# DVE's weights and ACT's diagonals behind the step of mixing in each turn of a two-layer decoder trunk

## The chip, the cores and the metric

The kernel runs on one core of a Trainium2 chip. The metric is the device time of one execution in microseconds (us). Engines are named as in the profile: PE multiplies matrices, DVE and ACT are the vector and the scalar engine, POOL issues the gathers, SP issues the other loads.

## What is computed

Two layers (`DEPTH = 2`) over 256 rows of 1024 numbers, all in float32. Each layer is

```python
h = rms_norm(x, norm_mix); z = h @ w_in
mixed = concatenate([forgetting attention, dilated attention, differential attention, S5 state space])
x = x + mixed @ w_out
x = x + peer(rms_norm(x, norm_ffn), ...)
```

and `peer` is a retrieval of experts. For each row, 8 heads find 16 experts each out of 16384, with a gate for each; then

```python
ug = u_tab[ids]                                  # 128 rows of 1024 numbers for each row
act = gelu(einsum('td,thkd->thk', xc, ug)) * gate
vg = v_tab[ids]                                  # another 128
out = einsum('thk,thkd->td', act, vg)
```

So each row of x needs 128 rows of the table u and 128 of the table v. They are gathered from HBM and make up most of the traffic.

## The kernel before, in words

The 256 rows are two blocks of 128 (a row of x to a partition), and there are two layers, so there are four **passes**, numbered 0 to 3, each one block in one layer. In each pass the retrieval (`PEER`) takes 128 gathers of u and 128 of v, each of 128 rows of 4 KB. They are worked in 32 **turns** of four (`RING_G = 4`, `HALVES = 32`). POOL issues them (lines 1337 to 1352) in the order four of u, four of v, four of u, and so on, into two rings of eight slots. A gather of u into a slot waits until DVE has used the slot's last content two turns back (`dots_done`), one of v until PE has (`v_used`). What waits at POOL holds up all gathers behind it.

A turn i of pass n has four parts:

- **dots** (`take_dots`, lines 1004 and 616): DVE multiplies each of the four gathered tiles of u with h and sums, four instructions of line 1011; ACT then takes the gelu of the four sums (line 623).
- **weigh** (`weigh`, lines 1014 and 626): DVE waits for the gelu and multiplies it with the gates (line 1020, a tile of 128x4). ACT then makes four diagonal matrices of 128x128 out of the four columns of weights (line 632).
- **a step of mixing**: while pass n is at its retrieval, the engines work at the first part of pass n+1, the projection, the attention heads, the S5 scan, the output projection, the queries and the scores. It is cut into 32 steps, one for each turn (`mix` in `plan_steps`): steps 0 to 5 the projection, 6 to 19 the heads and the S5 scan, 20 to 23 the output projection, 24 the second norm, 25 to 28 queries and scores, 29 to 31 the last searches for the best keys. Some searches of the own pass (`own`, in turns 0 to 5) stand ahead of them. Pass 3 has no mixing, only its own searches in turns 0 to 5.
- **rows of v** (`add_rows`, line 1302): PE multiplies each of the four diagonals with its gathered tile of v and adds up in PSUM, 16 instructions of line 1315. For each tile it waits for the gather of v and for its diagonal (`diag_ready`).

The order of all this is one list, written by `plan_steps` (lines 190 to 212). Every engine walks the same list (`walk`, line 352) and issues, in that order, its own share of each entry. PE, DVE and ACT each run their instructions in that order, so whatever stands in the list ahead of an entry is issued ahead of it on that engine, and a wait holds up all behind it. PE has no share in "weigh", DVE and ACT have none in "rows of v", and POOL and SP do not walk the list. Within a step of mixing the engines hand work to each other: in turn 9, for instance, PE computes logits (line 1177), DVE takes their maximum (line 860) and turns back the S5 input (lines 820 and 821), and ACT takes the exponentials (line 568).

Passes 0 and 2 carry the mixing of the second block of rows, whose attention sees 256 keys; pass 1 carries that of the first block of layer two, which sees 128.

At the end of a pass DVE adds the sum in PSUM to x (`gathered`, line 1023), behind the first weigh of the next pass.

Of the kernel before, what the change touches and what calls it, by code (L numbers as in the profile page):

```python
# [127 lines left out]
def plan_steps():  # L128

    project = [[f"project {k}", f"project {k + 1}"] for k in range(0, KC, 2)]  # L130
    start = [["rows 0", "square 0"], ["mean 0", "project 0", "project 1"], ["project 2"], ["project 3", "project 4"],
             ["project 5"], ["row", "project 6", "project 7", "z"]]
    middle = [["s5 in", "lam", "qk sums"],
              ["bu", "qk scale 0"],
              ["keys 0", "turn back 0"],
              ["logits 0", "softmax 0", "turn back 1"],
# [8 lines left out]
              ["heads 3", "gate rows"],  # L145
              ["glu", "mixed rows 0"],
              ["out 0", "gated"],
              ["mixed rows 1", "out 1"],
              ["out 2"],
              ["out 3"],  # L150
              ["rows 1", "square 1", "gain"],
              ["query 0", "mean 1"]]
    search = [["score 0", "query 1", "best 0"], ["score 1", "query 2", "best 1"], ["score 2", "query 3", "pairs 0"],
              ["score 3", "ids 0"], ["best 2"], ["best 3"]]
    tail = [["pairs 1"], ["ids 1"], ["pairs 2"], ["ids 2"], ["pairs 3"], ["ids 3"]]
    mix = start + middle + search
    assert len(mix) <= HALVES
    plan = []

    def do(names, n):  # L160
        for name in names:
            word = name.rsplit(" ", 1)
            if word[-1].isdigit():
                plan.append((word[0], n, int(word[1])))
            else:
                plan.append((name, n, 0))

    first = [["lines", "steps 0", "rows 0", "square 0", "phases 0", "mean 0", "tables 0"],
             ["columns 0", "columns 1", "columns 2", "columns 3", "z 0"],
             ["columns 4", "s5 in", "qk sums 1", "turned 0", "row", "columns 5", "bu", "qk scale 2", "lam"],  # L170
             ["keys 0", "columns 6", "turn back 0"],
# [6 lines left out]
             ["keys 2", "heads 2", "logits 6", "co sums"]] + middle[10:14] + \  # L178
        [["out 0", "gated", "steps 1", "phases 1"], ["mixed rows 1", "out 1", "out 2", "out 3", "rows 1", "square 1", "gain"],
         ["tables 1", "query 0", "turned 1", "mean 1"],  # L180
         ["score 0", "best 0", "pairs 0", "query 1", "score 1", "ids 0", "query 2", "score 2", "query 3", "score 3"]]
    for names in first:
        do(names, 0)

    inner = [["best 1"], ["rows 0", "square 0", "best 2"], ["mean 0", "best 3"],
# [3 lines left out]
    for n in range(PASSES):  # L190
        if n == 0:
            own = [[name for name in names if name.split()[0] in ("best", "pairs", "ids")] for names in inner]
            mixing = [[name for name in names if name.split()[0] not in ("best", "pairs", "ids")] for names in inner] + middle + search
        else:
            own = tail
            mixing = mix if n + 1 < PASSES else []
        assert len(mixing) <= HALVES
        for i in range(HALVES):
            plan.append(("dots", n, i))
            plan.append(("weigh", n, i))  # L200
            if i == 0 and n:
                plan.append(("gathered", n - 1, 0))
            if i == 0:
                plan.append(("rows of v", n, i))
            if i < len(own):
                do(own[i], n)
            if i < len(mixing):
                do(mixing[i], n + 1)
            if i:
                plan.append(("rows of v", n, i))  # L210
    plan.append(("gathered", PASSES - 1, 0))
    return plan

def trunk(nc, x_in, w_in, w_out, row_in, gain_ffn, s5_in, glu_w, peer_wq, keys_t, table_u, table_v,
          rel_bias, const_in, bucket_in, out):
    ctx = ExitStack()
    with ctx:
# [128 lines left out]
        def o_at(g):  # L347
            return ps[:, 3, 0:256] if g == 1 else ps[:, 7, 256:512]

        plan = plan_steps()  # L350

        def walk(steps):
# [1097 lines left out]
```

## Time and profile before

| | us |
|---|---|
| median of 3 runs | 1757.97 (1753.53 to 1762.16) |
| the profiled execution, its own time | 1762.91 |
| its span, first to last instruction | 1761.1 |
| mean granted clock of PE | 0.922 of full |
| PE busy (matmuls) | 1477.7 |
| DVE busy | 1128.0 |
| ACT busy | 455.9 |
| POOL busy | 1128.3 |
| data moved by DMA | 645.19 MB, 366 GB/s over the span |

A row of the timeline gives the start, the duration, the engine, the line, the operation, and in brackets how long the engine stood idle before it and who ended that. "issue" means that the profile shows no event that ended the wait, "remote" that the semaphore rose at a time at which no recorded instruction ended. PE's ends are modelled and its instructions overlap, so that the next start is the better mark for the end of a group. In a row of windows the columns are the stretch, its length, the busy time of each engine with the number of instructions, the granted clock, the busy share of the DMA engines and the rate in GB/s.

### The profile page before, as it was taken

The numbers are of one execution on the slowest core, as the hardware profiler recorded it, in microseconds if no ns is written. First come the engines' busy times: TensorE is split into PE (matmuls) and PEld (weight loads), VectorE is DVE, ScalarE is ACT, GpSimd is POOL, SyncE is SP. The second block draws the span as 40 slices with busy tenths as digits, with TensorE's granted clock in tenths as the row PEclk, the third lists the DMA queues.
The fourth block names the chain that finished last, engine by engine and source line by source line (L and its number), as shares of the span: only waits on it lengthen the run. The fifth ranks groups of instructions, "written<-read, shape, count | busy, mean of one in ns | idle before, by whom it ended". The sixth has DMA issues, their size and how long they took to land.

```text
span 1761.1 us, 15802 instructions
## 1 busy us (share of the span) xinstructions
PE 1477.7 (84%) x4750; PEld 790.2 (45%) x4750; DVE 1128.0 (64%) x2756; ACT 455.9 (26%) x1110; POOL 1128.3 (64%) x1038
## 2 busy tenths in 40 slices
PE   7797898979988798887998699888998777767677
PEld 4566344544364344443465245454456333322222
DVE  5746878675467787774446787864546995444443
ACT  3331224342111214342122133433221122111111
POOL 1003647777765657677776667777775777677774
PEclk9878998989999999998999899999999988898889
DMA  9535999999999999999999999999999999999997
GB/s 369 191 120 196 416 410 386 358 337 375 396 403 412 414 410 409 409 337 360 393 403 410 411 412 409 390 354 367 370 397 404 346 359 364 361 366 381 369 372 308
DMA packets 178899, 645.19 MB, mean 366 GB/s; under 512 B 18042, under 2 KB 18554, under 8 KB 174976
## 3 DMA queue, kind: packets, MB, share of 16 engines
q0 software_dynamic: 148576, 539.58, 79.4%
q1 hardware_dynamic: 30240, 104.62, 15.1%
q8 instruction: 39, 0.64, 0.1%
q14 instruction: 44, 0.36, 0.1%
HBM read 641.48 MB, written 4.21 MB: 367 GB/s over the span
## 4 chain that ended last, share of the span: by engine, by line
PE 27%; POOL 26%; DMA 17%; issue 12%; DVE 9%; another core or an unknown queue 8%; ACT 1%; SPq 0%; POOLq 0%; DVEq 0%; ACTq 0%
PE ps L1315 15%; POOL ring_v L1351 13%; POOL ring_u L1346 13%; DMA ring_u<-table_u,ids 9%; PE ps L1289 4%; DMA ring_v<-table_v,ids 4%; DVE ring_u L1011 3%; PE ps L1109 3%; DMA W<-peer_wq 2%; PE ps L1272 1%; DMA toep<-lines 1%; DMA bias<-toep 0%; PE ps L1299 0%; PE ps L1177 0%
## 5 line engine op out<-in xcount | busy, mean ns | idle before, releaser
L1315 PE MATMUL ps<-ring_v,diag 128*128 128x512 f32 x2048 | 987.3, 637 | 199.5 <-ACT diag L632 99.1
L1011 DVE CUSTOM_DVE_ANT_0 ring_u<-ring_u,h 128x1024 f32<-128x1024 f32 x512 | 613.4, 1224 | 336.2 <-DMA ring_u<-table_u,ids 225.2
L1351 POOL DMA_INDIRECT ring_v<-table_v,ids x512 | 563.6, 1101 | 302.7 <-PE ps L1315 143.0
L1346 POOL DMA_INDIRECT ring_u<-table_u,ids x512 | 558.4, 1091 | 287.3 <-issue 154.2
L1315 PEld LDWEIGHTS ps<-ring_v,diag 128*128 128x128 f32 x2048 | 409.0, 205 | 729.0 <-issue 679.7
L623 ACT ACTIVATE acts<-dots,small 128x4 f32<-128x4 f32 x128 | 38.0, 297 | 915.1 <-DVE dots L1011 696.5
L632 ACT ACTIVATE diag<-cst,weights 128x128 f32<-128x128 f32 x512 | 163.5, 390 | 29.3 <-DVE weights L1020 19.9
L1289 PE MATMUL ps<-hT,W 128*128 128x128 f32 x896 | 107.1, 278 | 13.4 <-issue 7.3
L1289 PEld LDWEIGHTS ps<-hT,W 128*128 128x128 f32 x896 | 104.2, 194 | 16.7 <-issue 16.4
L1109 PE MATMUL ps<-W,hT 128*128 128x512 f32 (+2 forms) x288 | 107.2, 529 | 3.6 <-issue 3.6
L1109 PEld LDWEIGHTS ps<-W,hT 128*128 128x128 f32 x288 | 55.1, 192 | 58.2 <-issue 56.3
L1272 PE MATMUL ps<-W,hT 128*128 128x512 f32 x128 | 59.5, 611 | 0.8 <-DVE hT L925 0.8
L1020 DVE TENSOR_TENSOR weights<-acts,gates 128x4 f32<-128x4 f32 x128 | 20.8, 163 | 57.3 <-ACT acts L623 43.8
L623 ACT ACT_TABLE_LOAD x41 | 52.6, 1283 | 1.3 <-issue 0.6
L608 ACT ACTIVATE W<-ps 128x512 f32<-128x512 f32 x16 | 9.6, 597 | 132.7 <-PE ps L1289 77.5
L1011 DVE DVE_READ_ACCUMULATOR2_ANT dots<- 128x1 f32 x512 | 42.1, 82 | 0.0
L860 DVE TENSOR_REDUCE small<-ps 128x4 f32<-128x512 f32 (+1 forms) x16 | 15.3, 956 | 39.4 <-remote 19.5
L1272 PEld LDWEIGHTS ps<-W,hT 128*128 128x128 f32 x128 | 24.7, 196 | 30.8 <-issue 29.6
L568 ACT ACTIVATE W<-ps,small 128x128 f32<-128x128 f32 (+1 forms) x64 | 26.1, 419 | 34.6 <-DVE small L861 26.3
L1177 PE MATMUL ps<-W 128*128 128x256 f32 (+1 forms) x128 | 33.0, 341 | 0.2 <-DMA bias<-toep 0.2
L1224 PE MATMUL ps<-zkv,W 128*128 128x64 f32 x144 | 21.7, 296 | 7.4 <-issue 6.0
L1224 PEld LDWEIGHTS ps<-zkv,W 128*128 128x128 f32 x144 | 21.6, 219 | 12.8 <-issue 12.8
(270 smaller groups left out, 1134.8 us busy)
## 6 DMA issues: line engine op xcount, KB each, us to landing
W<-w_in SPq DMA_DIRECT2D x24, 1282.0 KB
W<-peer_wq SPq DMA_DIRECT2D x14, 2048.0 KB
W<-w_out SPq DMA_DIRECT2D x4, 4096.0 KB
ring_u<-table_u,ids POOLq DMA_INDIRECT x512
ring_v<-table_v,ids POOLq DMA_INDIRECT x512
W<-w_in SPq DMA_DIRECT2D x4, 1024.0 KB, 10.7
ring_u<-peer_wq SPq DMA_DIRECT2D x2, 2048.0 KB, 17.0
W<-keys_t SPq DMA_DIRECT2D x4, 1024.0 KB
```

The costliest lines, as they stand in the source:

```text
L568: a.activation(pbuf[:, i, 0:nk], lg[:, i * nk:(i + 1) * nk], ACT.Exp, bias=small[:, 72 + i:73 + i], accum_out=small[:, 80 + i:81 + i]).the ...
L623: a.activation(acts[:, g * RING_G:(g + 1) * RING_G], dots[:, g * RING_G:(g + 1) * RING_G], ACT.Gelu_apprx_tanh, scale=ffn_rstd[n % NB]).th ...
L632: a.activation(diag[:, s, :], ident, ACT.Copy, scale=weights[:, s:s + 1]).then_inc(diag_ready, 1)
L1011: v.tensor_tensor_reduce(ring_u[:, s, :], ring_u[:, s, :], h[:, b, :], 1.0, 0.0, ALU.mult, ALU.add, dots[:, s:s + 1]).then_inc(dots_done, 1)
L1109: mm = pe.matmul(ps[:, 2 + i, 0:c1 - c0], hT[:, k, :], win[:, slot, c0:c1], start=(k == 0), stop=(k == KC - 1))
L1177: pe.matmul(dst, q, k, start=True, stop=False)
L1224: mm = pe.matmul(o_at(g)[:, i * HD:(i + 1) * HD], pT[:, i * (b + 1) + s, :], zkv[:, s, v0 + i * HD:v0 + (i + 1) * HD], start=(s == 0), sto ...
L1272: mm = pe.matmul(ps[:, 2 + c, :], hT[:, k, :], wout_v[:, k, c * 512:(c + 1) * 512], start=(k == 0), stop=(k == KC - 1))
L1289: mm = pe.matmul(ps[:, 6 + q % 2, i * P:(i + 1) * P], wq_at(n, q)[:, k, i * P:(i + 1) * P], hT[:, k, :], start=(k == 0), stop=(k == KC - 1))
L1315: mm = pe.matmul(ps[:, c, :], diag[:, s, :], ring_v[:, s, c * 512:(c + 1) * 512], start=(k == 0), stop=(k == SLOTS - 1), skip_group_check= ...
L1346: gp.indirect_dma_start(ring_u[:, k % RING, :], None, table_u, bass.IndirectOffsetOnAxis(ap=ids[:, b, k:k + 1], axis=0)).then_inc(u_in[k % ...
L1351: gp.indirect_dma_start(ring_v[:, k % RING, :], None, table_v, bass.IndirectOffsetOnAxis(ap=ids[:, b, k:k + 1], axis=0)).then_inc(v_in[k % ...
```

## The change

In the list of `plan_steps`, "weigh" keeps its place only in turn 0 of each pass. In the turns 1 to 31 it comes behind the own searches and the step of mixing, right ahead of "rows of v".

```diff
@@ -197,7 +197,8 @@
         assert len(mixing) <= HALVES
         for i in range(HALVES):
             plan.append(("dots", n, i))
-            plan.append(("weigh", n, i))
+            if i == 0:
+                plan.append(("weigh", n, i))
             if i == 0 and n:
                 plan.append(("gathered", n - 1, 0))
             if i == 0:
@@ -207,6 +208,7 @@
             if i < len(mixing):
                 do(mixing[i], n + 1)
             if i:
+                plan.append(("weigh", n, i))
                 plan.append(("rows of v", n, i))
     plan.append(("gathered", PASSES - 1, 0))
     return plan
```

## Rows read from the trace of the kernel before

**Rows 1.** The page: the span, and PE's costliest group.
```profile
span 1761.1 us, 15802 instructions
...
L1315 PE MATMUL ps<-ring_v,diag 128*128 128x512 f32 x2048 | 987.3, 637 | 199.5 <-ACT diag L632 99.1
```
**Rows 2.** Waits over the span: who waited for whom, in total, times, longest.
```profile
POOL ring_v L1351 <- PE ps L1315: 143.0, 109, 6.8
...
DVE weights L1020 <- ACT acts L623: 43.8, 91, 6.7
```
**Rows 3.** Windows of passes 1 and 2 (PE, PEld, DVE, ACT, POOL busy).
```profile
586.00:995.00 409.00, 350.89 (x1156) 186.05 (x1156) 271.85 (x670) 110.92 (x276) 283.94 (x257) 0.94 1.01 394
995.00:1395.00 400.00, 363.38 (x1214) 199.83 (x1214) 272.75 (x660) 115.82 (x277) 281.25 (x252) 0.94 1.00 385
```
**Rows 4.** Timeline of PE in pass 2, turns 6, 8, 9, 11 and 20.
```profile
1080.86 7.03 PE L1315 MATMUL ps<-ring_v,diag 128*128 128x512 f32 x16
...
1104.10 9.68 PE L1315 MATMUL ps<-ring_v,diag 128*128 128x512 f32 x16 [5.10 <-issue]
...
1117.06 7.03 PE L1315 MATMUL ps<-ring_v,diag 128*128 128x512 f32 x16
...
1137.06 7.11 PE L1315 MATMUL ps<-ring_v,diag 128*128 128x512 f32 x16 [1.56 <-ACT diag L632]
...
1246.30 4.03 PE L1315 MATMUL ps<-ring_v,diag 128*128 128x512 f32 x9
```
**Rows 5.** Window of turns 9 to 20 of pass 2, all instructions.
```profile
1111.00:1246.30 135.30, 120.87 (x416) 69.55 (x415) 89.31 (x173) 49.61 (x121) 103.02 (x89) 0.95 0.96 360
```
**Rows 6.** The same window, the rows of v alone (line 1315; PE and PEld).
```profile
1111.00:1246.30 135.30, 83.50 (x184) 35.03 (x183) 0.95 0.96 360
```
**Rows 7.** Timeline of DVE in pass 2: turns 9, 11, 13, 14.
```profile
1119.73 1.22 DVE L821 TENSOR_TENSOR W<-W 128x1024 f32<-128x1024 f32 x1
...
1136.32 0.16 DVE L1020 TENSOR_TENSOR weights<-acts,gates 128x4 f32<-128x4 f32 x1 [0.36 <-ACT acts L623]
...
1164.12 1.23 DVE L860 TENSOR_REDUCE small<-ps 128x4 f32<-128x1024 f32 x1 [8.01 <-remote]
...
1167.95 1.23 DVE L846 TENSOR_TENSOR W<-W 128x1024 f32<-128x1024 f32 x1
...
1178.49 0.29 DVE L892 COPY h<-ps 128x128 f32<-128x128 f32 x1 [4.01 <-remote]
...
1181.30 1.22 DVE L850 TENSOR_TENSOR W<-W 128x1024 f32<-128x1024 f32 x1
```
**Rows 8.** Timeline of ACT in pass 2: turns 6, 11 and 28.
```profile
1087.07 0.23 ACT L558 ACTIVATE small<-small 128x32 f32<-128x32 f32 x1
...
1136.52 1.28 ACT L632 ACTIVATE diag<-cst,weights 128x128 f32<-128x128 f32 x4 [0.23 <-DVE weights L1020]
1137.70 0.57 ACT L578 ACTIVATE W<-ps 128x512 f32<-128x512 f32 x1
...
1142.52 0.21 ACT L568 ACTIVATION_READ_ACCUMULATOR W<-ps,small 128x1 f32 x1
...
1361.33 0.60 ACT L608 ACTIVATE W<-ps 128x512 f32<-128x512 f32 x1 [10.25 <-PE ps L1289]
```
**Rows 9.** Timeline of PE in pass 3: two groups of rows of v.
```profile
1420.67 7.11 PE L1315 MATMUL ps<-ring_v,diag 128*128 128x512 f32 x16 [2.71 <-ACT diag L632]
1430.92 10.10 PE L1315 MATMUL ps<-ring_v,diag 128*128 128x512 f32 x16 [3.14 <-ACT diag L632]
```
**Rows 10.** Timeline of DVE at the end of pass 2, turn 30 and turn 31's first.
```profile
1373.97 0.16 DVE L1020 TENSOR_TENSOR weights<-acts,gates 128x4 f32<-128x4 f32 x1 [0.36 <-ACT acts L623]
...
1379.45 1.22 DVE L1011 CUSTOM_DVE_ANT_0 ring_u<-ring_u,h 128x1024 f32<-128x1024 f32 x1
```
**Rows 11.** Timeline of POOL in pass 2: first gather of v of turns 11 and 30.
```profile
1124.48 1.99 POOL L1351 DMA_INDIRECT ring_v<-table_v,ids  x1 [0.30 <-issue]
...
1363.28 1.20 POOL L1351 DMA_INDIRECT ring_v<-table_v,ids  x1 [1.75 <-PE ps L1315]
```

## The prediction, made before the changed kernel was built or run

> **What bounds the kernel now.** I went from the page to the waits, then to windows of the passes, and last to the timelines of PE, DVE and ACT in single turns. The page shows PE's rows of v as the costliest group: 987.3 us busy in a span of 1761.1, with 199.5 us of idle time before it [rows 1]. The waits show that POOL's gathers of v waited 143.0 us for PE to free slots, and that DVE waited 43.8 us for the gelu ahead of its weights [rows 2]. In the passes with mixing the DMA engines are fully busy (shares 1.01 and 1.00), and PE is busy for 351 us of 409 and 363 of 400 [rows 3]. So the gathers and PE share the bound, and neither has much to spare. A turn in which both run well lasts about 10.3 us: rows of v of turn 8 begin at 1104.10 and of turn 20 at 1246.30, 142.2 us for 12 turns or 11.85 each [rows 4], stalls included (below).
>
> What keeps PE that busy is the present order. The diagonals are made before the step of mixing, so PE ends its part of the step and goes right on with rows of v. In turn 9 the logits end and rows of v begin at 1117.06 [rows 4], while DVE and ACT do their part of that step beneath them: DVE is done at 1120.95, 3.9 us later [rows 7]. The 7 us of rows of v cover DVE's and ACT's share of nearly every step.
>
> **What the change does, part by part.** It adds and removes no instruction. It moves 1 of DVE and 4 of ACT in each of the turns 1 to 31. No DMA is in a moved step, and POOL's and SP's own orders stay.
>
> *What it may give.* DVE needn't wait for the gelu, since its mixing stands between: at most the 43.8 us of [rows 2]. Three of four passes have mixing, so 33 us. It counts only where DVE ends the turn, in about a quarter of the turns (the searches, by the plan): 8 us. ACT's mixing also starts up to 1.28 us sooner, the four diagonals [rows 8]; that is contained in the chains below, which start from PE's end.
>
> *What it costs.* Rows of v of turn i need diagonals that now stand behind DVE's and ACT's whole step i, and where this needs PE's step i the three follow one another: PE's step, the tail on DVE or ACT, weights and first diagonal, rows of v. The hand-over is 0.7 us, from DVE's weights at 1136.32 to PE at 1137.06 [rows 4, 7]. Behind the waiting PE stands its next step, so DVE and ACT get theirs later too: the loss doesn't overlap.
>
> I work out turns 9 to 20 of pass 2. Rows of v take 6.9 us a turn at the full clock (7.03 less the overlap with the next), 12 times: 82.4 us. PE's steps there are all its work less the rows of v: 120.87 - 83.50 = 37.4 us [rows 5, 6]. Tails: 3.9 us in turn 9, where the step's DVE part ends at 1120.95 [rows 7]. In turn 11 ACT works from 1137.70 to 1142.73, 5.0 us [rows 8], of which 0.7 can lie beside PE's step: 4.3. In turn 13 DVE works from 1164.12 to 1169.2: 5.1. In turn 14 from 1178.49 to 1182.5: 4.0 [rows 7]. With four hand-overs that is 20.1. Turns 10 and 20 have no tail. For the other six (12 and 15 to 19) I bound it: not less than the hand-over, 4 us together, and not more than half the mean of the four, 2.2 each or 13; I take 9, as their DVE and ACT parts are single short instructions in most. Sum: 82.4 + 37.4 + 20.1 + 9 = 149 us, against 142.2 now: +7.
>
> Two things come on top. **Stalls:** in turn 13 PE's logits ended by its record near 1161, but DVE got them only at 1164.12 after 8.01 us of idle time, released by no recorded instruction, and in turn 14 there is another such wait of 4.01 us [rows 7]. 12 turns of 10.4 us would be 125, so the stalls are about 17 of the 142.2. What they are the trace doesn't show. If they stay whole, the new chain is 17 longer; if they come from the full DMA engines and go, nothing is added. I take 9, the middle, with both ends for the range. [...]
>
> So turns 9 to 20 of a 256-key pass cost 7 + 9 + 7 = 23 us (7 to 36). There are two, passes 0 and 2. Pass 1 has 12.5 us less PE work [rows 3] in about the same length, as its attention is over 128 keys; I take 23 - 12 = 11. Together 57 us.
>
> *Turns 1 to 8.* Here PE's projection is longer than DVE's searches of the own pass, so what is late is mostly covered. Turn 6 is not: its rows of v began at 1080.86 and ACT's step ended at 1087.30 [rows 4, 8], 7 us late with the hand-over. Part is given back, since rows of v of turn 8 waited 5.10 us anyway [rows 4]. I take 5 us in passes 1 and 2, and 10 in pass 0, whose own searches lie there whole: 20 us (8 to 35).
>
> *Turns 23 to 31.* In the four query turns ACT's diagonals wait for its copy of the queries, which starts at 1361.33 when PE is done and takes 0.60 [rows 8]: with the hand-over 1.4 us, 5.6 a pass, of which about 2 fall into waits for the queries' weights. Turns 23 and 24 (x plus projection; norm) have tails of 1 to 3 us: 4 a pass. In the last searches DVE works 5.5 us between weights and the next dots [rows 10]; rows of v come that much later, and I take 4 us a pass, since there the gathers are tied to PE: POOL's v of turn 30 starts at 1363.28, right when turn 28's rows of v free the slot, while the v of turn 11 starts 7.4 us behind the start of turn 9's rows, 5.7 behind its first free slot [rows 4, 11]. Together 12 a pass, 36 us (20 to 50). Those 5.7 us are the only cover in the middle, and it is used up once; a lateness that adds up turn by turn isn't covered.
>
> Pass 3 has searches in five turns and no mixing: no cost, since each gather there is slower than the chain.
>
> Sum: 57 + 20 + 36 - 8 = 105 us. On the profiled execution's 1762.9 us that is 1868; it lies 5 us above the median of the runs, so I give 1863.
>
> **Rivals.** (1) *The gathers hide it.* The DMA engines are at 1.00, and a turn may be as long as its 4.2 MB need whatever PE does. For it: rows 3. Against it: 12 turns of gathers fill 125 us and the chain alone is 149. Time: 1758. Chance 0.05. [...] (2) *Faster.* DVE ends more turns than I think: the gelu waits go (33 us), and PE's waits are for gathers, not diagonals. It decides if the tails lie beneath waits for v that PE has anyway, in turns 9 to 20 above all. Time: 1758 - 33 = 1725. Chance 0.04. (3) *Half as slow.* Stalls and clock add nothing and the middle costs 7 + 7 + 0, with 8 and 20 elsewhere: 14 + 8 + 20 - 8 = 34, so 1792; chance 0.17. (4) *Much slower.* Stalls stay whole, each gap halves the clock, and lateness reaches POOL and so DVE's dots: 2 x 36 + 24 + 35 + 50 = 181, so 1939; chance 0.14. That the change does nothing is excluded where DVE's step waits for PE, as the lists are walked in order.
>
> **How the numbers follow.** The forecast has 0.60. The range runs from 1795, rival 3, to 1930, near rival 4. A measurement of this kernel can tell about 0.5% (9 us) from no change. Slower by more: 0.60 + 0.17 + 0.14 = 0.91; faster by more: 0.04; within: 0.05.
>
> **What would show it.** In the profile after, PE's idle time before line 1315, 199.5 now, grows to 300 or more, released by ACT's diagonals. Turns 9 to 20 of pass 2 take some 165 us in place of 142, with the DMA share there below 0.9. DVE's wait for the gelu falls below 15 us. The granted clock falls below 0.92. PE's busy time grows only by the clock. It is wrong if the DMA share stays at 1.00 in the middle, if turns 9 to 20 keep their length, or if the loss lies in the query turns alone.

## The result, and the profile after

The changed kernel takes 1877.97 us (median of 10 runs, 1855.81 to 1891.51), the kernel before beside it 1758.0 (10 runs, 1752.36 to 1763.18): a ratio of 1.066, with a 95% interval of 1.0621 to 1.0699. The profiled execution of the kernel after took 1874.93 us, with a mean granted clock of 0.902 (before 0.922). Lines stand two higher than before: 1315 is 1317, 1011 is 1013, 1020 is 1022, 632 is 634. In the runs further down lines stand up to four higher than before.

From the page of the kernel after: the span, PE's costliest group, ACT's diagonals, and the chain that ended last by engine.

```profile
span 1873.1 us, 15802 instructions
...
PE 50%; issue 14%; DVE 11%; POOL 10%; DMA 8%; ACT 4%; another core or an unknown queue 3%; POOLq 0%; SPq 0%; ACTq 0%; DVEq 0%
...
L1317 PE MATMUL ps<-ring_v,diag 128*128 128x512 f32 x2048 | 1015.1, 653 | 334.2 <-ACT diag L634 186.9
...
L634 ACT ACTIVATE diag<-cst,weights 128x128 f32<-128x128 f32 x512 | 163.2, 391 | 222.6 <-DVE weights L1022 141.1
```

From the waits of the kernel after:

```profile
POOL ring_v L1353 <- PE ps L1317: 350.5, 216, 12.4
...
PE ps L1317 <- ACT diag L634: 186.9, 62, 10.7
...
DVE weights L1022 <- ACT acts L625: 6.9, 15, 1.7
```

Of the 112 us between the two spans, PE's idle time ahead of the rows of v holds 135 (334.2 against 199.5 [rows 1]) and their longer busy time 28 (1015.1 against 987.3); PE's other waits shrank in return, so that all its busy time grew by 17.6 us (1477.7 to 1495.3) and all its idle time by 94. POOL's waits for slots of v grew from 143.0 to 350.5 us [rows 2]: the gathers now wait for PE. DVE's wait for the gelu fell from 43.8 to 6.9 [rows 2].

I cut both traces where the rows of v of turns 8, 20 and 31 begin, and so from pass to pass ("up to turn 8" starts at turn 31 of the pass before). What each stretch gained, passes 0, 1 and 2 in turn:

| stretch | passes 0, 1, 2 | sum | predicted |
|---|---|---|---|
| up to turn 8 | 9.4, 0.4, 5.7 | 15.5 | 20 |
| turns 8 to 20 | 24.4, 11.8, 25.1 | 61 | 57 |
| turns 20 to 31 | 9.1, 17.0, 8.2 | 34 | 36 |
| pass 3 | | 3 | 0 |

Pass 0's first stretch starts at the start of the span; its turn 0 began 5.6 us earlier in the kernel after, and from there on it grew by 15 us. One execution of each kernel stands behind this table, and the old order scatters between executions: in turns 8 to 20, which runs 2 and 3 below leave as they were, the three passes together took 420 us here, 415 in run 2 and 430 in run 3, and a single pass differed by up to 14 us. So the sums of the table are good to some 10 us, and the medians of runs 1 to 3 are the firmer evidence of where the loss lies.

The middle of pass 2, by windows from rows of v to rows of v (turn 8 to turn 20). The kernel before:

```profile
1104.10:1246.30 142.20, 127.77 (x425) 72.46 (x426) 95.06 (x179) 52.40 (x129) 106.78 (x93) 0.93 0.96 362
```

and the kernel after, first the same turns, then its stretch that answers to [rows 5], then the rows of v alone in that, which answer to [rows 6]:

```profile
1181.90:1349.20 167.30, 133.94 (x425) 74.22 (x426) 86.03 (x170) 50.05 (x124) 101.70 (x94) 0.89 0.83 297
...
1187.00:1349.20 162.20, 128.85 (x414) 71.85 (x413) 85.93 (x168) 47.84 (x119) 97.97 (x90) 0.88 0.82 294
...
1187.00:1349.20 162.20, 92.33 (x182) 38.03 (x181) 0.88 0.82 294
```

Of the 25 us, PE's busy time took 6.2 (133.94 less 127.77) and its idle time 19.0 (167.3 - 133.9 = 33.4 against 142.2 - 127.8 = 14.4). Where the idle time lies, the timeline of PE shows: rows of v of turns 9, 11, 13 and 14 of pass 2.

```profile
1203.21 9.38 PE L1317 MATMUL ps<-ring_v,diag 128*128 128x512 f32 x16 [10.74 <-ACT diag L634]
...
1229.05 10.12 PE L1317 MATMUL ps<-ring_v,diag 128*128 128x512 f32 x16 [5.04 <-ACT diag L634]
...
1262.28 8.87 PE L1317 MATMUL ps<-ring_v,diag 128*128 128x512 f32 x16 [5.76 <-ACT diag L634]
...
1278.24 9.42 PE L1317 MATMUL ps<-ring_v,diag 128*128 128x512 f32 x16 [4.72 <-ACT diag L634]
```

Turns 11, 13 and 14 wait 5.04, 5.76 and 4.72 us: the tails of 4.3, 5.1 and 4.0 plus the hand-over of 0.7 that the prediction had. The rows of v behind each of the four gaps take 8.87 to 10.12 us and not 7.03; the granted clock over these four rows was 0.75, 0.70, 0.80 and 0.75. Turn 9 waits 6 us more than its 3.9 + 0.7. Its DVE instructions:

```profile
1198.74 1.23 DVE L862 TENSOR_REDUCE small<-ps 128x4 f32<-128x1024 f32 x1 [16.74 <-remote]
...
1201.22 1.22 DVE L823 TENSOR_TENSOR W<-W 128x1024 f32<-128x1024 f32 x1
1202.47 0.16 DVE L1022 TENSOR_TENSOR weights<-acts,gates 128x4 f32<-128x4 f32 x1
```

The tail itself, from 1198.74 to PE's 1203.21, is 4.5 us. PE's last logits had ended by its record at 1192.5 (the last pair began at 1191.88 and took 0.59), 6 us before DVE got them. It is one of the waits that no recorded instruction ends, and the changed order puts it in front of the diagonals.

### The profile page after: what moved, and what is told of

It is laid out like the page before. It is cut to its first block, busy times and chain, and to the rows that moved or that the text cites. A ratio compares the mean times of both kernels' runs of the same rounds, so it can differ in the third digit from the quotient of the medians.

```text
span 1873.1 us, 15802 instructions
## 1 busy us (share of the span) xinstructions
PE 1495.3 (80%) x4750; PEld 794.5 (42%) x4750; DVE 1126.2 (60%) x2756; ACT 453.6 (24%) x1110; POOL 1098.2 (59%) x1038
## 4 chain that ended last, share of the span: by engine, by line
PE 50%; issue 14%; DVE 11%; POOL 10%; DMA 8%; ACT 4%; another core or an unknown queue 3%; POOLq 0%; SPq 0%; ACTq 0%; DVEq 0%
PE ps L1317 34%; POOL ring_u L1348 5%; POOL ring_v L1353 5%; PE ps L1291 4%; DMA ring_u<-table_u,ids 4%; DVE ring_u L1013 3%; DMA ring_v<-table_v,ids 3%; PE ps L1111 3%; PE ps L1274 2%; ACT diag L634 1%; PE ps L1226 1%; DVE small L862 1%; PE ps L1096 1%; PE ps L1179 1%
## 5 line engine op out<-in xcount | busy, mean ns | idle before, releaser
L1317 PE MATMUL ps<-ring_v,diag 128*128 128x512 f32 x2048 | 1015.1, 653 | 334.2 <-ACT diag L634 186.9
L1353 POOL DMA_INDIRECT ring_v<-table_v,ids x512 | 542.5, 1060 | 459.3 <-PE ps L1317 350.5
L1317 PEld LDWEIGHTS ps<-ring_v,diag 128*128 128x128 f32 x2048 | 420.4, 210 | 883.9 <-issue 870.6
L1013 DVE CUSTOM_DVE_ANT_0 ring_u<-ring_u,h 128x1024 f32<-128x1024 f32 x512 | 611.5, 1224 | 291.0 <-DMA ring_u<-table_u,ids 218.2
L1348 POOL DMA_INDIRECT ring_u<-table_u,ids x512 | 549.4, 1073 | 270.9 <-issue 155.7
L1291 PE MATMUL ps<-hT,W 128*128 128x128 f32 x896 | 103.3, 275 | 0.5 <-issue 0.4
L940 DVE MAX8 W<-ps 128x8 f32<-128x128 f32 x64 | 14.2, 284 | 53.1 <-PE ps L1301 53.1
## 6 DMA issues: line engine op xcount, KB each, us to landing
W<-w_in SPq DMA_DIRECT2D x4, 1024.0 KB, 11.1
ring_u<-peer_wq SPq DMA_DIRECT2D x2, 2048.0 KB, 17.3
```

The costliest lines, as they stand in the source:

```text
L1013: v.tensor_tensor_reduce(ring_u[:, s, :], ring_u[:, s, :], h[:, b, :], 1.0, 0.0, ALU.mult, ALU.add, dots[:, s:s + 1]).then_inc(dots_done, 1)
L1291: mm = pe.matmul(ps[:, 6 + q % 2, i * P:(i + 1) * P], wq_at(n, q)[:, k, i * P:(i + 1) * P], hT[:, k, :], start=(k == 0), stop=(k == KC - 1))
L1317: mm = pe.matmul(ps[:, c, :], diag[:, s, :], ring_v[:, s, c * 512:(c + 1) * 512], start=(k == 0), stop=(k == SLOTS - 1), skip_group_check= ...
L1348: gp.indirect_dma_start(ring_u[:, k % RING, :], None, table_u, bass.IndirectOffsetOnAxis(ap=ids[:, b, k:k + 1], axis=0)).then_inc(u_in[k % ...
L1353: gp.indirect_dma_start(ring_v[:, k % RING, :], None, table_v, bass.IndirectOffsetOnAxis(ap=ids[:, b, k:k + 1], axis=0)).then_inc(v_in[k % ...
```

## Experiments

Ratios are to the kernel before on the same chip, with 95% intervals; us of gain or loss are mostly the ratio less one, times 1758. In the short diffs `behind` is true where "weigh" stands behind the step.

**1 to 3: where the loss lies.** Each run changes only some turns:

```diff
+            behind = i in range(6, 21)     # 1;  2: range(21, 32);  3: range(1, 6)
+            if not behind:
+                plan.append(("weigh", n, i))
...
+            if behind:
+                plan.append(("weigh", n, i))
```

> Weigh stands behind the step of mixing in turns 6 to 20 alone, and ahead of it elsewhere. Theory A (in each turn PE's step, the tail on DVE or ACT, the diagonal and rows of v follow one another, and each turn pays for itself): these turns carry 61 us of the middle and some 5 of turns 6 to 8, so +65 us on the kernel before, 1823 us (1805 to 1840). Theory B (the loss comes when late rows of v make the gathers of v late in every turn, so that it takes all turns together): less than half of the whole 120, under 1805.

> Weigh stands behind the step in turns 21 to 31 alone. Theory A: the 34 us by which these turns grew in the profile after, 1792 us (1780 to 1805). Theory B: under 1775. If the late searches of turns 29 to 31 cost nothing by themselves, 1785 or less.

> Weigh stands behind own searches and projection in turns 1 to 5 alone, in all four passes. Theory A: 5 to 15 us, 1768 us, since the projection covers DVE's searches except in pass 0. Theory B: within 5 us of the kernel before. The three parts together should give the whole 120 us by theory A, and clearly less by theory B.

Turns 6 to 20: 1830.82 us, 1.0366 (1.031 to 1.0422). Turns 21 to 31: 1803.25, 1.0207 (1.0155 to 1.0258). Turns 1 to 5: 1776.53, 1.0052 (1.0014 to 1.0089). These are 64, 36 and 9 us, as theory A had them. Their sum, 6.25%, is the 6.6% of the whole within the intervals. So the three parts add up, as far as this can tell: the intervals of the three together leave room for some 15 us either way. The loss isn't in the query turns alone.

**4: the four long tails.** "Weigh" is behind in turns 9, 11, 13 and 14 only.

```diff
+            behind = i in (9, 11, 13, 14)
```

> Weigh stands behind the step in turns 9, 11, 13 and 14 alone, the four with tails of 4 to 5 us. Theory A: chain 82.4 + 37.4 + 20.1 = 140 us for turns 9 to 20, with stalls and clock some 156 against 142, so +14 in passes 0 and 2 and +5 in pass 1: 1791 us (1775 to 1805). If single late turns are taken up by the slack of the ring (5.7 us), theory B: under 1768.

1799.27 us, 1.0166 (1.0105 to 1.0226), 29 us, near the 33 expected. Turns 8 to 20 became 20.7, 4.0 and 27.0 us longer in the three passes, 52 together where the change itself has 61. Turns 20 to 31 are 6.2 us shorter than before in pass 0 and 6.5 in pass 2, but also 6.7 longer in pass 1, and run 3, which changes none of them either, has -7.0, +6.5 and -2.5 there: whether anything comes back is not shown.

**5: ACT's diagonals alone.** DVE's weights keep their place ahead of the step, ACT's diagonals go behind.

```diff
-            if i == 0:
-                plan.append(("weigh", n, i))
+            plan.append(("weights of v", n, i))    # DVE alone
+            if i == 0:
+                plan.append(("diagonals", n, i))   # ACT alone
...
-                plan.append(("weigh", n, i))
+                plan.append(("diagonals", n, i))
```

> DVE's weights stay ahead of the step of mixing in all turns, ACT's four diagonals alone stand behind it in turns 1 to 31. Theory A1 (the diagonals wait for whichever of the two engines ends its step last): steps that only DVE does (own searches, last searches, turn 12) cost nothing now, and turns 13 and 14 cost 2 to 3 us less; some 75 us remain, 1838 us (1820 to 1855). Theory A2 (the loss is DVE's weights being late, ACT would be ready in time): within 15 us of the kernel before.

1832.63 us, 1.0474 (1.0403 to 1.0544). ACT's part alone brings some 83 us of the 116. The other 1.9% (give or take 0.8), about 33 us, is what DVE's part adds. So the move of DVE's weights is a loss too and not a gain, although its wait for the gelu nearly goes away. In the traces it lies in turns 20 to 31, which were 157.5, 160.0 and 147.1 us long in the change and 141.2, 144.2 and 136.4 here (before: 148.4, 143.0, 138.9), and in the middle, where the change took 20 us more; turns 1 to 8 took 20 less. In turns 29 to 31 DVE has the searches between gelu and weights.

**6: the turns without a tail.** Here only those turns are changed in which DVE and ACT wait for nothing of PE's step.

```diff
+            behind = i in (2, 3, 4, 10, 20, 21, 22)
```

> Weigh stands behind the step in turns 2, 3, 4, 10, 20, 21 and 22 alone, whose steps have no work on DVE or ACT that waits for PE. Theory A: no chain, so no loss, and DVE saves its wait for the gelu, 0.45 us in 21 turns at most: within 0.5% of the kernel before, 0 to 8 us faster if at all. If a late place costs by itself, 7 of 31 turns of 120 us: 27 us slower.

1781.67 us, 1.0141 (1.0101 to 1.0181). I had expected no change or a gain: a miss. In the trace, turn 10 is 7 to 16 us longer in the three passes (17.7 to 25.6 us, where the kernel before and runs 2 and 3 have 9.2 to 12.9) and turn 21 3 to 8, 54 us together, where the whole trace is only 19 longer. Its cause is taken up by runs 11 and 12.

**7 and 8: half the bytes of each gather.** From the third turn on the gathers fetch rows of 2 KB in place of 4 KB, into half of each slot (`half_u` and `half_v` are the tables seen as twice as many rows of 2 KB, so the same numbers fetch other content, the rest of a slot stays stale, and DVE's product is written to half a slot). Run 7 does this to the kernel before, run 8 to the one after.

```diff
-    gp.indirect_dma_start(ring_u[:, k % RING, :], None, table_u, ...
+    wide = D if m < 2 else D // 2
+    gp.indirect_dma_start(ring_u[:, k % RING, 0:wide], None, table_u if m < 2 else half_u, ...   # v alike
```

> The kernel before with gathers of half the bytes: each row of u and v brings 2 KB from the third turn on, and the other half of the slot keeps what it had (the output leaves that part out); DVE writes its products as bfloat16 into the slot. The work of PE, DVE and ACT is the same. The gathers then bound no turn: pass 3 falls from 11.3 to some 7 us a turn (-130 us) and the other passes come near PE's own time (-100 us): 1530 us (1480 to 1600).

> The changed kernel with the same half gathers. Theory A (a chain of PE, DVE or ACT, diagonal, PE that needs no gather): only pass 3 and few other turns get faster, 1720 us (1680 to 1760), and the difference to the kernel before with half gathers grows from 120 to 150 us or more. Theory B (the loss is late gathers): the difference shrinks below 80 us.

Run 7: 1732.76 us, 0.9872 (0.9845 to 0.9899), where I had expected about 1530. Run 8: 1849.65, 1.0547 (1.051 to 1.0585). Both are misses, the largest here: run 8 was expected near 1720, and the distance at 150 us or more (theory A) or below 80 (theory B). Turns 8 to 20 of pass 2 and then pass 3 (from turn 31 to turn 31) in windows of run 7:

```profile
1066.00:1202.30 136.30, 126.68 (x426) 72.10 (x425) 94.12 (x177) 50.99 (x126) 104.57 (x94) 0.95 0.63 181
...
1345.30:1709.30 364.00, 262.24 (x513) 107.78 (x513) 198.27 (x427) 59.14 (x170) 286.77 (x254) 0.88 0.64 184
```

The DMA engines are at 0.64 with 184 GB/s, and pass 3 is as long as before (364.0; before 362.3 with a share of 0.96 and 368 GB/s). So in pass 3 the bytes weren't what bound it. What stays the same is the number of gathers that POOL issues. The timeline of POOL in run 7:

```profile
1503.63 0.95 POOL L1353 DMA_INDIRECT ring_v<-table_v,ids  x1 [0.30 <-issue]
1504.88 0.94 POOL L1348 DMA_INDIRECT ring_u<-table_u,ids  x1 [0.30 <-issue]
...
1508.63 0.95 POOL L1348 DMA_INDIRECT ring_u<-table_u,ids  x1 [0.30 <-issue]
1509.88 1.97 POOL L1353 DMA_INDIRECT ring_v<-table_v,ids  x1 [0.30 <-issue]
```

Each is busy for 0.94 us or more with 0.30 between, the mean in pass 3 being 286.77 / 254 = 1.13. Busy and gaps together fill 286.8 + 254 x 0.30 = 363 of the 364 us, at a DMA share of 0.64. So pass 3 of this run is bound on POOL's issue and not on the DMA engines. In the kernel before POOL's issue fills 265.2 + 252 x 0.30 = 341 of pass 3's 362.3 us. The distance between runs 7 and 8 is 117 us, as between the two kernels: the loss of the change doesn't hang on the bytes. It didn't grow as theory A had it, because run 7 gained so little.

**9 and 10: fewer gathers.** One gather in four is left out, in the kernel before (run 9) and after (run 10); the fourth dot of a turn is then h times h and the fourth row of v a stale one.

```diff
     for k in range(RING_G * i, RING_G * (i + 1)):
+        if m >= 2 and k % RING_G == 3:
+            continue
```

> The kernel before, with one gather in four of u and of v left out from the third turn on (the rows of the table that these slots should hold are not fetched, so the fourth dot of each turn is h times h and the fourth row of v is a stale one; DVE, ACT and PE run the same instructions). Halving the bytes of each gather had not shortened the turns, so theory F: the floor of a turn is POOL's issue, 1.24 us for each of 8 gathers, 9.9 us. With 6 gathers it is 7.4 us: pass 3, 362 us now, falls to some 300 (26 turns without searches, 2.4 us less each), the passes with mixing gain some 15 us each where PE isn't the bound, and the whole is near 1650 us. Rival G: the floor is something else that halving the bytes didn't touch (DVE's chain from dots to rows of v, or the time from a gather's issue to its landing): pass 3 stays over 345 us and the whole over 1725.

> The changed kernel with the same gathers left out (one in four of u and of v, from the third turn on). If the loss of the change is the chain of PE's step, DVE's and ACT's part, the diagonals and the rows of v, then it doesn't need the gathers: pass 3 falls as in the run beside it, the passes with mixing keep their length, and the distance between this run and that one is as large as the 120 us between the kernels after and before, or larger, up to 160, since the kernel before gains more where the gathers held it: near 1785 us. If part of the loss came through POOL (slots of v freed late, and gathers behind them), the distance shrinks below 100.

Run 9: 1540.64 us, 0.8715 (0.8667 to 0.8763). Run 10: 1752.12, 0.9918 (0.9889 to 0.9947). Run 9 was expected near 1650 us and run 10 near 1785. Theory F is right in its direction, and pass 3 has the length that it gave (292.0 against "some 300"; run 10: 295.2), but the passes with mixing gained 36 to 64 us each and not 15. The distance between the two is 0.1203 of 1758, 211 us, and not 120 to 160. A gather left out takes its bytes and the wait for its landing along, too; that it isn't the bytes, run 7 shows, and that it isn't the time to landing, only POOL's full track in pass 3 of run 7 speaks for. The middle of pass 2 (turns 8 to 20) of run 9:

```profile
983.70:1108.60 124.90, 121.64 (x424) 69.98 (x425) 96.47 (x182) 52.17 (x129) 87.58 (x73) 0.99 0.88 313
```

and of run 10:

```profile
1143.00:1303.10 160.10, 133.41 (x425) 73.94 (x426) 89.03 (x174) 50.36 (x125) 73.09 (x73) 0.90 0.70 238
```

This is the cleanest pair of the study. With the gathers out of the way the old order runs at PE's own pace (121.6 busy of 124.9 us, clock 0.99), and the new order needs 160.1: 12 us more of PE by the clock, 23 more of idle time. With all gathers the new order takes 167.3 in pass 2, and in pass 0 160.5 against 160.4. Rows of v of turns 9, 11, 13, 14 and 16 in run 10:

```profile
1158.08 8.80 PE L1319 MATMUL ps<-ring_v,diag 128*128 128x512 f32 x16 [4.51 <-ACT diag L634]
...
1183.33 10.15 PE L1319 MATMUL ps<-ring_v,diag 128*128 128x512 f32 x16 [5.04 <-ACT diag L634]
...
1216.59 8.89 PE L1319 MATMUL ps<-ring_v,diag 128*128 128x512 f32 x16 [5.76 <-ACT diag L634]
...
1232.57 9.43 PE L1319 MATMUL ps<-ring_v,diag 128*128 128x512 f32 x16 [4.72 <-ACT diag L634]
...
1258.76 9.98 PE L1319 MATMUL ps<-ring_v,diag 128*128 128x512 f32 x16 [2.16 <-ACT diag L634]
```

The waits of turns 11, 13 and 14 are those of the kernel after to the hundredth, and turn 9 is back at 4.51. The chain from PE's step over the tail to the diagonals sets them; thinning the gathers changed none of the three.

**11: the complement of run 6.** The seven turns without a tail keep the old order, all others change.

```diff
+            behind = i in (1, 5, 6, 7, 8, 9, *range(11, 20), *range(23, 32))
```

> The complement of the run with the seven turns 2, 3, 4, 10, 20, 21 and 22 alone: here just those keep their weights and diagonals ahead of the step, and turns 1, 5 to 9, 11 to 19 and 23 to 31 have them behind. That run lost 1.4%, which I hadn't expected. Theory H: those turns cost only because DVE, whose dots wait for gathers, wasn't ahead of PE in them, while in the whole change the late turns around them put DVE ahead; then this run loses as much as the whole change, 6.2 to 6.7%, so 1866 to 1875 us. Theory I: the cost of a turn adds up whatever its neighbours do; then it is the whole less 1.4, 5.2%, 1848 us.

1891.84 us, 1.0711 (1.0652 to 1.077). It loses as much as the whole change; theory I's 1.052 is outside the interval. So those seven turns cost 1.4% alone and, within the intervals, nothing in company. The traces agree: turns 20 to 22 last 10.4, 10.5 and 10.3 us in pass 2 of the kernel after, as before, and turn 10 lasts 12.1, 10.7 and 12.7 us there against 17.7 to 25.6 in run 6. In turn 10 of pass 2 of the kernel after DVE's weights stand at 1212.39, 3.5 us before PE is ready for them at 1215.89. That DVE is ahead because the late turns around it hold PE back fits this, but it was not tried by itself.

**12: turn 10 alone.**

```diff
+            behind = i in (10,)
```

> The kernel before with weights and diagonals behind the step in turn 10 alone, whose step is DVE's (differ 0 and the scan, 5.2 us) with nothing that waits for PE in that turn. My prediction gave it no cost. In the run with seven such turns, turn 10 was 7 to 16 us longer in three passes while neighbours gave part of it back. Theory H: DVE begins this step only when the gathers have let it do the dots, so its 5.2 us stand between the gelu and the diagonals: 3 to 5 us a pass, 9 to 15 in all, 0.5 to 0.9%. The prediction's claim: nothing, within 0.2%.

1775.07 us against 1768.7, 1.0019 (0.9985 to 1.0053). The interval holds both no cost and the lower end of theory H's 0.5 to 0.9%, so the time alone doesn't decide. The trace shows what happens in turn 10: it is 9.2, 11.7 and 4.3 us longer in passes 0, 1 and 2. PE in turn 10 of pass 1, rows of v:

```profile
735.65 9.03 PE L1319 MATMUL ps<-ring_v,diag 128*128 128x512 f32 x16 [7.02 <-ACT diag L636]
```

and DVE ahead of it, where 727.12 is one of the dots of turn 10, the scan is its step, and the weights come last:

```profile
722.78 0.69 DVE L864 TENSOR_REDUCE small<-ps 128x4 f32<-128x512 f32 x1 [9.70 <-remote]
...
727.12 1.22 DVE L1015 CUSTOM_DVE_ANT_0 ring_u<-ring_u,h 128x1024 f32<-128x1024 f32 x1
...
732.25 2.62 DVE L841 TENSOR_TENSOR_SCAN W<-mags,W 128x128 f32<-128x128 f32 x8
734.91 0.16 DVE L1024 TENSOR_TENSOR weights<-acts,gates 128x4 f32<-128x4 f32 x1
```

DVE was held 9.70 us by turn 9's logits, so its dots ended only at 730.6 and its own step then stood between them and the weights. In pass 1 turn 13 is 7.0 us shorter than in the kernel before, but runs 2 and 3, which leave both turns alone, have it 3.7 to 4.9 us shorter as well, so this isn't the work of turn 10. By this trace a step without PE costs nothing only where DVE is ahead. How run 6 came to 1.4%, of which turn 10 brings at most 0.5, is left open; in the traces 12 of its 19 us lie behind turn 20, with the scatter said above.

## Why the prediction was right, and where it was not

**The main step held.** Rows of v of turn i wait for PE's step, the tail and the hand-over. The tails of 3.9, 4.3, 5.1 and 4.0 us plus 0.7 stand in run 10 as 4.51, 5.04, 5.76 and 4.72. The six turns for which I took 9 us between bounds of 4 and 13 have 6.7 (all idle time of that window, 160.1 - 133.4 = 26.7, less the four waits). The chain I summed to 149 us, and 156 with the clock, is 160.1 there, and the 125 us that I had for the old order without its stalls are 124.9 in run 9.

**The clock.** I took 7 us a stretch, between 0 and 12. In turns 9 to 20 the rows of v went from 83.50 [rows 6] to 92.33, 8.8 us. Between runs 9 and 10 PE's busy time differs by 12. The granted clock fell from 0.95 [rows 5] to 0.88. The traces of the two kernels have two levels of it: 47 stretches at 0.50 and 47 at 1.00 in the kernel before, 55 and 55 in the one after. Windows of the kernel before over the two groups of [rows 9], the second one at its start and at its end:

```profile
1420.67:1427.78 7.11, 7.11 (x16) 2.93 (x16) 6.90 (x22) 0.73 (x3) 5.49 (x6) 1.00 0.91 315
...
1430.92:1436.40 5.48, 5.48 (x7) 2.38 (x8) 5.10 (x12) 3.62 (x6) 4.17 (x4) 0.50 0.96 357
...
1437.20:1441.00 3.80, 3.80 (x9) 1.33 (x7) 3.78 (x7) 0.00 (x0) 3.19 (x3) 1.00 1.01 384
```

In the kernel after, all four rows of v behind long gaps started at 0.50, were at 1.00 some 3.5 to 6 us later, and took 1.8 to 3.1 us more than 7.03. In run 10 the four add 9.2 us and turn 16, 9.98 us behind a gap of 2.16 at a granted clock of 0.71, adds the other 3; the forecast had no clock cost for it. So all four gaps paid; my reason for taking less, one row of pass 3, was weak. The length of the gap alone doesn't decide: in [rows 9] 2.71 us of idle time left the clock at 1.00, and the row behind 3.14 us had 0.70.

**The floor was named wrongly.** I wrote that gathers and PE share the bound, and took the DMA share of 1.00 as the sign of it. The gathers did hold the kernel before, yet not by bytes: half the bytes gave 0.9872, three quarters of the gathers 0.8715. POOL's issue takes 106.78 + 93 x 0.30 = 135 of the 142.2 us of turns 8 to 20 of pass 2, and with half the bytes it still takes 133 of 136.3. It isn't the whole bound where there is mixing: from turn 31 to turn 31 it fills 361 of 409 us in pass 1 and 357 of 400 in pass 2. Rival 1's 125 us for twelve turns of gathers was too low by these rows. For the forecast the error cost little, as the new chain is longer than either. It would have been large for a change in the gathers, and it was in my expectation for run 7.

**The stalls.** I had 17 us of them and took 9. Turn by turn, pass 2 of the kernel before equals run 9 to 0.1 us but for turns 9, 14, 15, 18 and 19, which are 2.6, 3.2, 1.2, 0.6 and 9.8 us longer, 17.3 together. Ahead of the rows of v of turns 14, 15 and 19 DVE waited for PE without a recorded instruction that ended the wait, 8.01 and 4.01 us [rows 7] and 12.64. With gathers left out they are rare: run 9 has one of more than 3.5 us in turns 8 to 20 of its three passes, 7.2 us long. What they are stays open. In the kernel after, what is left of them is its length less run 10's: 0.1, 6.7 and 7.2 us in the three passes, the last being the 6 us of turn 9. So a middle value was near for pass 2 and too high for pass 0.

**Luck.** For turns 8 to 20 of pass 2 I had 165 us, 126.8 of PE busy and 38.1 idle; it was 167.3, 133.9 busy and 33.4 idle. The clock was taken too low and the stalls and short tails too high, and the two nearly cancel. The 11 us for pass 1 were hardly worked out; the 11.8 measured come from a kernel before with 28.5 us of stalls there (141.3 against run 9's 112.8), and without them (runs 9 and 10) the same stretch costs 34.

**Turns 1 to 8.** Predicted 20, measured 15.5. Without the gathers' hold (runs 9 and 10) they cost 11.3 (from turn 1), 17.2 and 13.6, 42 us: turn 6 became 6.9 us longer in pass 2, as worked out, and then turns 7 and 8 add 2.4 and 1.8. In the full kernels part of it falls on waits that the kernel before had anyway (its turn 8 of pass 2 has 12.8 us where run 9's has 8.4).

**Turns 21 to 31.** Predicted 36, measured 34. In runs 9 and 10 three query turns of each pass go from 14.9 to 16.2 us, 1.3 each where I had 1.4; turns 23 and 24 from 10.3 and 9.7 to 12.4 and 12.0 in pass 2, 4.4 together where I had 4; turn 31 from 9.4 or 9.5 to 15.8, 17.3 and 11.1, 5.3 on the mean where I had 4. The old order scatters by some 10 us here too, so the nearness of 34 to 36 says less than run 2's 36 us.

**What I gave back.** The 8 us for the gelu were not there. The wait fell below the 15 us I had named, but run 5 shows that DVE's half of the change adds a loss of 33 us. The 37 us by which DVE's wait for the gelu shrank (43.8 to 6.9) were worth nothing here. That it is the searches in front of the weights that cost more is my reading of turns 20 to 31; no run moved them alone.

**The rivals.** (1) The gathers hide it: they hide a part. The change costs 211 us where they are thinned out (runs 9 and 10) and 116, by the ratio, where they are whole. The part that they hide is what the kernel before already spent on them. (2) Faster: PE's waits are for diagonals, 186.9 us, not for v. (3) Half as slow: its middle of 14 us was 61. (4) Much slower, 181: runs 9 and 10 show even more, 211, where the cover is gone; in the full kernel the stalls stayed only in part.

The forecast of 1863 lies 15 us below the measured 1878. The largest shares of that are turns 8 to 20 (4 us), the 8 us of the gelu and 3 us of pass 3, less 6 us in the other two stretches; the rest is how the profiled executions stand to the medians (after 3 us below, before 5 above, less 2 outside the stretches).

## What to carry to other kernels

Where engines walk one list, put what the busiest engine waits for ahead of the steps that themselves wait for that engine: behind them, each step's tail became idle time of the busiest engine here, the sum of tail and hand-over in each turn (4.51 to 5.76 us in the four turns of run 10), plus what its clock lost (9.2 us over the rows of v of these turns). Work such a chain out from the timeline of one turn per kind; for the four long tails it held here to a tenth of a microsecond. A DMA share of 1.00 didn't say that bytes bound the kernel: with shares of 1.01 and 1.00 in passes 1 and 2 [rows 3], half the bytes (run 7) gave 0.9872. Add up the issuing engine's busy time and gaps, and change bytes and number of transfers separately.

## What the runs showed of the hardware

**The issue of a gather.** One gather of 128 rows costs POOL 0.94 us in most cases (0.93 to 0.96 in 700 of 1024 in the kernel before, in 705 in run 7), up to 1.99 in some (run 7: 2.00), and 0.30 to the next, with rows of 4 KB as with rows of 2 KB. The long ones run beside DVE's dots (line 1011): in the kernel before, 140 of the 145 issues of more than 1.5 us overlap one of these instructions in time, in run 7 166 of 171. The mean is 1.24 us for the issues beside a dot and 0.96 for the others (run 7: 1.32 and 0.97). So POOL's issue isn't a fixed price here; no run changed the dots, and what passes between the two engines is open.

**The DMA share without full rate.** The share was 0.96 at 368 GB/s with rows of 4 KB and 0.64 at 184 GB/s with rows of 2 KB, in a pass of the same length. Half the bytes didn't halve the share.

**Completions of PE that come late and together.** In the kernel before, in pass 2, PE's heads (line 1224) ended by its record at 1217.1, with the next rows of v following:

```profile
1215.21 1.90 PE L1224 MATMUL ps<-zkv,W 128*128 128x64 f32 x16
...
1217.75 7.11 PE L1315 MATMUL ps<-ring_v,diag 128*128 128x512 f32 x16 [0.41 <-issue]
```

while DVE, which waits for just those heads, could read them only 12.7 us later:

```profile
1229.81 0.42 DVE L889 TENSOR_TENSOR h<-ps,small 128x256 f32<-128x256 f32 x1 [12.64 <-remote]
```

The semaphores of the gathers of v for these rows had risen by 1219.2, so it wasn't their landing. Four rises of PE's semaphore for slots of v followed in this turn at 1232.67 to 1232.85, within 0.2 us, though the four tiles are 1.7 us apart in PE's record. Such groups, of three or more rises less than 0.1 us apart, are 9 in passes 0 to 2 of the kernel before and 12 in run 12, but 2 in the kernel after, 3 in run 7, 1 in run 9 and none in run 10 (some rises are missing from every trace). They are rarer where the gathers move fewer bytes or wait more. Whether the matmuls themselves ran late, with their ends modelled too early, or only their signals came late, the traces don't show, and it was not tried.
